# Conditioning of layers 1 to 3 moved from TensorE to VectorE and ScalarE in an eight-core flow-matching step

## The chip, the cores and the metric

One Trainium2 chip; the program runs on all 8 of its cores, each with its own share of the tokens and with no traffic between them. The metric is the device time in microseconds of the slowest core.

## The reference, cut to what matters

Four layers. Layers 0 and 2 mix by attention, layers 1 and 3 by a convolution module; each is followed by a squared-ReLU MLP. Ahead of all that, every layer computes six vectors of 1024 (shift, scale and gate, twice) from a conditioning vector:

```python
def adaln(cond, w, b):
    # cond (..., D) -> six (..., D) modulation vectors
    m = jax.nn.silu(cond) @ w + b
    return jnp.split(m, 6, axis=-1)

for l in range(DEPTH):
    sh1, sc1, g1, sh2, sc2, g2 = adaln(c, w_ada[l], b_ada[l])
    h = modulate(rms_norm(x, norm_g[l, 0]), sh1, sc1)
    y = na_latent(h, ...) if l % 2 == 0 else conv_module(h, ...)
    x = x + g1 * y
    h = modulate(rms_norm(x, norm_g[l, 1]), sh2, sc2)
    x = x + g2 * jnp.square(jax.nn.relu(h @ w_up[l])) @ w_down[l]
```

`w_ada[l]` is 1024 x 6144. A core has two conditioning vectors: that of its first 1024 tokens and that of the context (its last 512), so the conditioning is a product of a 1024 x 6144 matrix with two columns. It depends on no token and can be done at any time before its layer.

## The kernel before, in words

Each core holds 1536 tokens as three column tiles (t) of 512, with the 1024 features on 8 x 128 partitions. Weights stream through a **ring** of three slots of 1 MB in bf16 (2 MB in f32 in memory, converted by the transfer, which POOL issues at line 1470). A slot holds one piece: 1024 rows by 512 columns, or 2048 by 256 for `down`. `piece_plan` (line 22) and the calls of `take_piece` give the order of use; `drop_piece` writes down, behind the last product of a piece, a load of the piece three further on into the same slot. The load waits for that product.

A planner (`make_plan`, line 288) writes the whole order out by hand, one list of jobs per engine; the engine programs below it turn each job into waits and one instruction or a few. All lists are worked off in order. `p.tick` releases the jobs of the norms that are kept back, and `p.bank` hands out PSUM banks, the longest free first.

A conditioning piece (`ada_piece`, line 302) is a ring piece too: 12 to a layer. TensorE multiplies it with the two columns of silu(cond) in 32 small matmuls (line 965: four groups of 128 outputs, 8 steps each), and VectorE adds the bias into `mods` (line 1308). `coef` (line 1315) makes 1 + scale times the norm's gain of them. Layer 0's first 4 come at the start, 6 more in its attention, the last 2 behind the first up pieces of its MLP. Each later layer's 12 come in the MLP of the layer before it, one behind each up and each down piece as long as there are any.

The MLP (`mlp`, line 374) has two halves (hf). In each, four up pieces: per piece 3 tiles x 4 products of 8 matmuls (line 953) into a bank, then ScalarE's relu into one of three slots (line 1195), then VectorE's square into `hid` (line 1342). Then four down pieces: per piece 3 tiles x 2 products of 16 matmuls, then VectorE's gated residual (line 1336). A down product needs the squares of its tile from all four up pieces of that half. In the second half the sums of the next norm run beside the down pieces, the last two of which are held together. The order of the tiles in an up piece is (2, 0, 1) in layers 0 and 2 and (0, 1, 2) in layers 1 and 3; in a down piece always (0, 1, 2).

The tables of attention (736 KB each) and the cached keys and values of layer 2 are asked for by `attention_tables(l + 1)` in layer 1's MLP, behind its first up piece. Memory regions are shared: `big` holds `hid` and the relu slots in an MLP, and other things in attention and convolution.

Of the kernel before, what the change touches and what calls it, by code (L numbers as in the profile page):

```python
# [7 lines left out]
F32 = mybir.dt.float32  # L8
# [13 lines left out]
def piece_plan():  # L22
    plan = []
    for l in range(DEPTH):
        for j in range(12):
            plan.append(("ada", l, j))
        if l % 2 == 0:
            for j in range(4):
                plan.append(("qk", l, j))
            for j in range(2):  # L30
                plan.append(("v", l, j))
            for j in range(2):
                plan.append(("o", l, j))
        else:
            for j in range(4):
                plan.append(("pw1", l, j))
            for j in range(2):
                plan.append(("pw2", l, j))
        for hf in range(2):
            for j in range(4):  # L40
                plan.append(("up", l, hf * 4 + j))
            for j in range(4):
                plan.append(("down", l, hf * 4 + j))
    return plan
# [8 lines left out]
def build_wall(inp):  # L53
# [26 lines left out]
    return wall  # L80

# [206 lines left out]
def make_plan():  # L288
# [11 lines left out]
    ada = []  # L300

# [72 lines left out]
    def mlp(l, order):  # L374
        if l + 1 < DEPTH:
            ada.extend((l + 1, j) for j in range(12))
        for hf in range(2):
            for j in range(hf * 4, hf * 4 + 4):
                n = p.take_piece("up", l, j)
                for t in order:  # L380
                    p.want_normed(t)
                    for fc in range(4):
# [5 lines left out]
                        p.tick(8)  # L388
                p.drop_piece(n)
                ada_piece()  # L390
                if j == 0 and l % 2 == 1 and l + 1 < DEPTH:
                    attention_tables(l + 1)
# [3 lines left out]
            for j in range(hf * 4, hf * 4 + 4 - 2 * hf):  # L396
                n = p.take_piece("down", l, j)
                for t in range(NT):
                    for fc in range(2):
                        b = dense("down", l, j, fc, t, n, at["hid", l, hf * 4 + 3, 3, t])  # L400
                        residual("down", l, j, fc, t, (j % 4) * 2 + fc, 40, b, ctx, 2)
                        p.tick(3)
                p.drop_piece(n)
                ada_piece()
        last = [p.take_piece("down", l, j) for j in (6, 7)]
# [425 lines left out]
    assert p.pieces == NPIECE and not p.unfinished and not ada  # L831
# [15 lines left out]
def build_program():  # L847
    nc = bass.Bass("TRN2", target_bir_lowering=False)
    xT_d = nc.dram_tensor("xT", [D, TOK], F32, kind="ExternalInput").ap()
    wall_d = nc.dram_tensor("wall", [NPIECE, 128, 4096], F32, kind="ExternalInput").ap()  # L850
    vec_d = nc.dram_tensor("vecs", [128, NV], F32, kind="ExternalInput").ap()
# [16 lines left out]
    scond = nc.alloc_sbuf_tensor("scond", [128, 8, 2], BF16)  # L868
    cst = nc.alloc_sbuf_tensor("cst_s", [128, 32], BF16)
# [26 lines left out]
    hid = cut(big, 0, 16 * TOK * 2, BF16).rearrange("p (c t) -> p c t", c=16)  # L896
    relu_t = [cut(big, 49152 + 2048 * n, 2048, F32) for n in range(3)]
# [34 lines left out]
    n96 = 32 * NT  # L932

# [200 lines left out]
    def scalar_program(e, sems):  # L1134
        w = Waits(e, sems)
        for job in plan.todo["act"]:
            kind, key = job[0], job[1]
            if kind == "cond":
                w.wait_ge(*at["vecs",])
                e.activation(out=scond[:, :, :].rearrange("p c s -> p (c s)"), in_=V("cond", 16),  # L1140
                             func=AF.Silu).then_inc(sems["cond"], 1)
            elif kind == "sq":
# [148 lines left out]
    def vector_program(e, sems):  # L1291
        w = Waits(e, sems)
        for job in plan.todo["dve"]:
# [7 lines left out]
            elif kind == "mods":  # L1301
                l, j = key
                b = job[2]
                w.wait_ge(*at["ada", l, j])
                if l >= 2:
                    for t in range(NT):
                        w.wait_ge(*at["normed", l - 2, 1, 7, t])
                e.tensor_tensor(out=mods[l % 2][:, j * 4:(j + 1) * 4, :],
                                in0=ps[b][:, 0:8].rearrange("p (j s) -> p j s", s=2),
                                in1=V("bada", 4, l * 48 + j * 4).unsqueeze(2).to_broadcast([128, 4, 2]),  # L1310
                                op=ALU.add).then_inc(sems["mods"], 1)
            elif kind == "coef":
# [148 lines left out]
    def pool_program(e, sems):  # L1461
        w = Waits(e, sems)
        for job in plan.todo["pool"]:
            kind, key = job[0], job[1]
            if kind == "load":
                n = key[0]
                here, emptied = job[2:]
                if emptied:
                    w.wait_ge(*emptied)
                e.dma_start(out=ring[here][:, :], in_=wall_d[n],  # L1470
                            max_dma_last_dim=8192).then_inc(sems[f"ring{here}"], 16)
            elif kind == "k_out":
# [38 lines left out]
            elif kind == "pads":  # L1511
                i, n, side = key
                w.wait_ge(*job[2])
# [40 lines left out]
    def sync_program(e, sems):  # L1554
        w = Waits(e, sems)
        for job in plan.todo["sp"]:
# [3 lines left out]
            elif kind == "x":  # L1560
                e.dma_start(out=xT[:, :, 0:512],
                            in_=xT_d.rearrange("(c p) t -> p c t", p=128)[:, :, 0:512]).then_inc(sems["ld_x0"], 16)
            elif kind == "kv_store":
# [115 lines left out]
```

## Time and profile before

| | us |
|---|---|
| median of 3 runs (2491.89 to 2493.95) | 2493.66 |
| the profiled execution, its own time | 2497.78 |
| its span on the slowest core (core 6) | 2495.9 |
| spans of the 8 cores | 2471.4 to 2495.9 |
| TensorE busy, weight loads beside it | 2328.3, 1124.4 |
| VectorE busy | 1154.8 |
| ScalarE busy | 1010.2 |
| POOL busy | 266.2 |
| queue of POOL's transfers | 169.30 MB, 39.0% of 16 engines' span |

The span runs from the first to the last instruction of a core; the time of a run is a little longer. Matmuls overlap each other, so that the mean of one is no measure of its cost; the distance between the starts of two points in the timeline is. L953 is line 953 of the kernel. In the timeline each row has its start, its length, the engine and the line; a bracket gives the idle time before it and what ended that.

### The profile page before, as it was taken

The page shows a single profiled execution, that of the slowest core. Times are in us where ns is not written, and L with a number is a line of the kernel's source. Part 1 is how long each engine was busy: PE and PEld are TensorE (multiplying, and loading weights), DVE is VectorE, ACT ScalarE, POOL GpSimd, SP SyncE. Part 2 cuts the span into 40 slices and gives each one's busy share as a digit, 9 for nine tenths or more (in the row PEclk, how much of TensorE's full clock was granted, in tenths as well). Part 3 has the DMA queues.
Part 4 walks back from the last instruction along what each step waited for, and adds up shares of the span by engine and source line. Part 5 has one row for each costly group of instructions (what it writes and reads, how often), then busy time and mean ns, then how long its engine had stood idle before and what let it go on. Part 6 is the DMA issues. An engine that isn't in the chain of part 4 may idle for free.

```text
span 2495.9 us, 42231 instructions; the slowest of 8 cores (2471.4 to 2495.9 us)
## 1 busy us (share of the span) xinstructions
PE 2328.3 (93%) x15751; PEld 1124.4 (45%) x15980; DVE 1154.8 (46%) x1720; ACT 1010.2 (40%) x1527; POOL 266.2 (11%) x375
## 2 busy tenths in 40 slices
PE   2888989999999989999999998999999998999997
PEld 1344544444444534444444554444444454444443
DVE  1466765323236675323245776532332568532323
ACT  2455775203243575103243667630223546620324
POOL 2111100000001141000002110000000214000000
PEclk9899999999999999999999999999999998999999
DMA  9855814556624306555423452255551520222222
GB/s 183 167 107 120 141 33 77 96 99 102 102 44 87 64 18 108 108 102 102 85 40 117 109 119 47 47 95 97 101 102 34 97 58 24 51 51 51 51 51 102
DMA packets 73486, 211.43 MB, mean 85 GB/s; under 512 B 6844, under 2 KB 13116, under 8 KB 73288
## 3 DMA queue, kind: packets, MB, share of 16 engines
q0 software_dynamic: 48592, 169.30, 39.0%
q1 hardware_dynamic: 24696, 39.41, 4.7%
q8 instruction: 133, 2.18, 0.4%
q14 instruction: 65, 0.53, 0.1%
HBM read 331.68 MB, written 31.48 MB: 146 GB/s over the span
## 4 chain that ended last, share of the span: by engine, by line
PE 80%; DMA 6%; issue 5%; DVE 5%; ACT 4%; SPq 0%; DVEq 0%; ACTq 0%; POOL 0%; POOLq 0%
PE ps L953 59%; PE ps L1002 10%; DMA ring<-wall 4%; PE ps L1084 3%; PE ps L1035 2%; DVE scr L1366 2%; PE ps L976 2%; PE ps L1063 2%; PE ps L965 1%; PE ps L1066 1%; DMA xTs<-xT 1%; DVE big L1446 1%; ACT hTs L1186 1%; ACT scr L1222 1%; DVE xTs L1336 1%
## 5 line engine op out<-in xcount | busy, mean ns | idle before, releaser
L953 PE MATMUL ps<-hTs,ring 128*128 128x512 bf16 x4075 | 906.3, 380 | 20.7 <-ACT hTs L1186 6.8
L953 PE MATMUL ps<-big,ring 128*128 128x512 bf16 x3010 | 674.3, 380 | 7.8 <-DMA ring<-wall 4.1
L953 PEld LDWEIGHTS ps<-hTs,ring 128*128 128x128 bf16 x4160 | 405.4, 98 | 505.3 <-issue 27.1
L1195 ACT ACTIVATE big<-ps 128x512 f32<-128x512 f32 x384 | 228.0, 597 | 760.3 <-PE ps L953 756.8
L953 PEld LDWEIGHTS ps<-big,ring 128*128 128x128 bf16 x3072 | 299.5, 98 | 362.8 <-issue 6.7
L1336 DVE SCALAR_TENSOR_TENSOR xTs<-ps,mod,xTs 128x512 f32<-128x512 f32 x288 | 213.6, 748 | 527.2 <-PE ps L953 499.3
L1342 DVE TENSOR_TENSOR big<-big 128x512 bf16<-128x512 f32 x384 | 263.6, 692 | 402.4 <-ACT big L1195 402.4
L1470 POOL DMA_DIRECT2D ring<-wall x140 | 100.5, 718 | 1667.2 <-PE ps L953 1183.7
L1150 ACT ACTIVATE scr<-xTs 128x512 bf16<-128x512 f32 x200 | 121.4, 622 | 300.6 <-DVE xTs L1336 257.4
L1366 DVE SCALAR_TENSOR_TENSOR scr<-ps,vecs_s,scr 128x512 f32<-128x512 f32 (+1 forms) x320 | 194.8, 663 | 37.0 <-PE ps L1035 36.0
L1002 PE MATMUL ps<-hTs,ring 128*128 128x512 bf16 x729 | 183.4, 390 | 22.8 <-ACT hTs L1186 15.0
L1205 ACT ACTIVATE scr<-scr 128x1024 bf16<-128x1024 f32 (+1 forms) x160 | 147.0, 919 | 104.9 <-DVE scr L1366 104.9
L1327 DVE TENSOR_TENSOR scr<-xTs,ps 128x512 f32<-128x512 f32 x216 | 138.1, 681 | 45.7 <-ACT ps L1171 41.4
L1186 ACT ACTIVATE hTs<-scr,mod,coef 128x512 bf16<-128x512 f32 x192 | 141.0, 801 | 32.4 <-DVE scr L1327 32.4
L1063 PE MATMUL ps<-scr,big 128*64 128x256 bf16 (+3 forms) x1024 | 118.1, 274 | 2.6 <-ACT scr L1205 1.8
L1002 PEld LDWEIGHTS ps<-hTs,ring 128*128 128x128 bf16 x768 | 69.3, 99 | 110.4 <-issue 44.8
L1066 PE MATMUL ps<-scr,onesb 128*64 128x256 bf16 (+3 forms) x1024 | 113.4, 268 | 0.0
L976 PE MATMUL ps<-scr,onesb 128*128 128x512 bf16 x193 | 70.5, 387 | 36.5 <-ACT scr L1150 35.4
L1035 PE MATMUL ps<-big 64*128 64x256 bf16 (+3 forms) x1024 | 81.2, 265 | 22.7 <-DVE scr L1366 10.3
L1002 PE MATMUL ps<-ring,hTs 128*128 128x512 bf16 x362 | 92.0, 399 | 10.6 <-DMA ring<-wall 7.4
L1211 ACT ACTIVATE scr<-ps,vecs_s 128x1024 bf16<-128x1024 f32 x64 | 70.7, 1105 | 72.3 <-PE ps L1035 47.6
L1351 DVE COPY big<-ps 128x512 f32<-128x512 f32 x96 | 66.0, 687 | 72.2 <-PE ps L1002 62.0
(84 smaller groups left out, 1543.2 us busy)
## 6 DMA issues: line engine op xcount, KB each, us to landing
ring<-wall POOLq DMA_DIRECT2D x140, 1024.0 KB, 11.2
kTo<-big SPq DMA_DIRECT2D x48, 256.0 KB, 3.8
vo<-big SPq DMA_DIRECT2D x48, 256.0 KB, 2.2
scr<-tabs POOLq DMA_DIRECT2D x16, 736.0 KB, 9.5
yT<-scr SPq DMA_DIRECT2D x24, 256.0 KB, 2.2
xTs<-xT POOLq DMA_DIRECT2D x2, 2048.0 KB, 28.7
scr<-big SPq DMA_DIRECT2D x64, 54.0 KB, 6.8
scr<-big POOLq DMA_DIRECT2D x64, 54.0 KB, 6.4
```

The source lines that it names most:

```text
L953: ins = e.matmul(ps[b], lhsT=wv[:, kc, fc * fw:(fc + 1) * fw], rhs=src[:, kc, t * 512:(t + 1) * 512], start=(kc == 0), stop=(kc == nk - 1))
L1002: ins = e.matmul(ps[b], lhsT=lhsT, rhs=rhs, start=(kc == 0), stop=(kc == 7))
L1035: ins = e.matmul(ps[b + par][:, o:o + n], lhsT=lhsT, rhs=q[pb:pb + 64, q0:q0 + n], start=(ent is st["ent"][0]), stop=True, skip_group_chec ...
L1063: e.matmul(ps[b][64 * par:64 * par + 64, c0:c0 + n], lhsT=src[:, c, h * 64:(h + 1) * 64], rhs=pt[:, par, o:o + n], start=first, stop=True, ...
L1066: ins = e.matmul(ps[b][64 * par:64 * par + 64, 256 + c0:256 + c0 + n], lhsT=ones_b[:, 0:64], rhs=pt[:, par, o:o + n], start=False, stop=Tr ...
L1186: e.activation(out=hT[:, c, t * 512:(t + 1) * 512], in_=ntmp[m % 3][:, :], func=AF.Identity, scale=coefs[l % 2][:, k, c, s_:s_ + 1], bias= ...
L1195: e.activation(out=relu_t[u % 3][:, :], in_=ps[b], func=AF.Relu).then_inc(sems["relu"], 1)
L1205: e.activation(out=pT[k % 4][:, :, 0:n], in_=zb[z % 2][:, :, 0:n], func=AF.Exp).then_inc(sems["probs"], 1)
L1327: e.tensor_tensor(out=ntmp[m % 3][:, :], in0=xs(c, t), in1=ps[b], op=ALU.mult).then_inc(sems["norm_mul"], 1)
L1336: e.scalar_tensor_tensor(out=out, in0=in0, scalar=mods[l % 2][:, g0 + fch, s_:s_ + 1], in1=out, op0=ALU.mult, op1=ALU.add).then_inc(sems[" ...
L1342: e.tensor_tensor(out=hid[:, (j % 4) * 4 + fc, t * 512:(t + 1) * 512], in0=relu_t[u % 3][:, :], in1=relu_t[u % 3][:, :], op=ALU.mult).then ...
L1366: e.scalar_tensor_tensor(out=zb[z % 2][:, :, o:o + n], in0=two[:, :, o:o + n], scalar=V("gate", 1, c * 4 + blk), in1=tab[hp % 2][:, :, o0: ...
```

## The change

The 36 conditioning pieces of layers 1 to 3 leave the ring. Their weights come transposed, with the outputs on the partitions, as 24 **halves** per layer (256 outputs each, two chunks of 128 x 1024, 0.5 MB in bf16) into two slots in `big` that are free in an MLP. For each chunk and each of the two conditioning vectors, VectorE multiplies 128 x 1024 weights with silu(cond), laid out on every partition, into an f32 buffer (one of two), and ScalarE copies the buffer onto itself and writes the sum of each row. These 96 **rows** per layer are placed in the plan of the MLP ahead of that layer: from the thirteenth up product on, three to every four up products, and one or two to a down product of the first half. SP brings cond in by a broadcast once, and ScalarE makes its silu after the tenth up product of layer 0. The tables of layer 2 are asked for behind the first down piece. The space for descriptors is halved, to 8 KB of a partition, which the new buffers take.

```diff
@@ piece_plan
-        for j in range(12):
+        for j in range(12 if l == 0 else 0):
             plan.append(("ada", l, j))
@@ new in make_plan
+    halves = []
+    rows = []
+    unsummed = []
+
+    def ada_begin(l):
+        room = ("products", p.count["products"])
+        if l == 1:
+            p.add("sp", "ld_cond", "cond_rows", (), room, by=16)
+        halves.extend((l, h) for h in range(24))
+        rows.extend((l, h, c, s_) for h in range(24) for c in range(2) for s_ in range(2))
+        for _ in range(2):
+            ada_load(room)
+
+    def ada_load(room):
+        if halves:
+            l, h = halves.pop(0)
+            p.add("pool", f"ld_ada{h % 2}", "ada_load", (l, h), room, by=16)
+
+    def ada_rows(count):
+        for _ in range(count):
+            if not rows:
+                return
+            l, h, c, s_ = rows.pop(0)
+            r = p.turn("ada_row")
+            p.add("dve", "ada_mul", "ada_mul", (l, h, c, s_), r)
+            p.n["ada_row_at", r] = (l, h, c, s_)
+            if c == 1 and s_ == 1 and h + 2 < 24:
+                ada_load(None)
+            ada_sums()
+            unsummed.append((l, h, c, s_, r))
+
+    def ada_sums():
+        if unsummed:
+            l, h, c, s_, r = unsummed.pop(0)
+            p.add("act", "ada_sum", "ada_sum", (l, h, c, s_), r)
+            if (h % 2, c, s_) == (1, 1, 1):
+                p.add("dve", "mods", "mods", (l, h // 2), None)
+                if h in (7, 19):
+                    p.add("dve", "mods", "coef", (l, h // 12))
@@ mlp
-            ada.extend((l + 1, j) for j in range(12))
+            ada_begin(l + 1)
+        done = 0
...
                         p.tick(8)
+                        done += 1
+                        if l == 0 and done == 10:
+                            p.add("act", "cond_rows", "silu_rows", ())
+                        if done > 12:
+                            ada_rows(1 if done % 4 else 0)
                 p.drop_piece(n)
                 ada_piece()
-                if j == 0 and l % 2 == 1 and l + 1 < DEPTH:
-                    attention_tables(l + 1)
...
                         p.tick(3)
+                        ada_rows(0 if hf else 2 if fc else 1)
                 p.drop_piece(n)
                 ada_piece()
+                if j == 0 and l % 2 == 1 and l + 1 < DEPTH:
+                    attention_tables(l + 1)
+        assert not rows
+        ada_sums()
@@ build_program
-    nc = bass.Bass("TRN2", target_bir_lowering=False)
+    nc = bass.Bass("TRN2", target_bir_lowering=False, dynamic_dma_scratch_size=8192)
...
+    scond_r = nc.alloc_sbuf_tensor("scond_r", [128, 2, D], BF16)
+    ada_first = nc.alloc_sbuf_tensor("ada_first", [128, D], F32)
+    ada_acc = nc.alloc_sbuf_tensor("ada_acc", [128, 2, 4, 2], F32)
...
+    ada_w = [cut(big, 55296 + 4096 * n, 4096, BF16).rearrange("p (c k) -> p c k", c=2) for n in range(2)]
+    ada_p = [ada_first[:, :], cut(big, 63488, 4096, F32)]
+    cond_r = cut(big, 63488, 8192, F32)
@@ scalar_program
+            elif kind == "silu_rows":
+                w.wait_ge(*at["cond_rows",])
+                e.activation(out=scond_r[:, :, :].rearrange("p s k -> p (s k)"), in_=cond_r[:, :],
+                             func=AF.Silu).then_inc(sems["cond_rows"], 1)
+            elif kind == "ada_sum":
+                l, h, c, s_ = key
+                r = job[2]
+                j = h // 2
+                w.wait_ge(*at["ada_mul", l, h, c, s_])
+                if (h % 2, c, s_) == (0, 0, 0) and j >= 2:
+                    w.wait_ge(*at["mods", l, j - 2])
+                e.activation(out=ada_p[r % 2], in_=ada_p[r % 2], func=AF.Copy,
+                             accum_out=ada_acc[:, j % 2, 2 * (h % 2) + c, s_:s_ + 1]).then_inc(sems["ada_sum"], 1)
@@ vector_program, mods: of layers 1 to 3 its input is ada_acc in place of a bank
+                if l:
+                    w.wait_ge(*at["ada_sum", l, 2 * j + 1, 1, 1])
+                    source = ada_acc[:, j % 2, :, :]
...
+            elif kind == "ada_mul":
+                l, h, c, s_ = key
+                r = job[2]
+                w.wait_ge(*at["ada_load", l, h])
+                w.wait_ge(*at["silu_rows",])
+                if ("ada_row_at", r - 2) in slot:
+                    w.wait_ge(*at[("ada_sum",) + slot["ada_row_at", r - 2]])
+                e.tensor_tensor(out=ada_p[r % 2], in0=ada_w[h % 2][:, c, :], in1=scond_r[:, s_, :],
+                                op=ALU.mult).then_inc(sems["ada_mul"], 1)
@@ pool_program
+            elif kind == "ada_load":
+                l, h = key
+                if job[2]:
+                    w.wait_ge(*job[2])
+                if l % 2 and job[2]:
+                    for stored in kv_last[l // 2]:
+                        w.wait_ge(*stored)
+                if h >= 2:
+                    w.wait_ge(*at["ada_mul", l, h - 2, 1, 1])
+                e.dma_start(out=ada_w[h % 2].rearrange("p c k -> p (c k)"), in_=wada_d[(l - 1) * 24 + h],
+                            max_dma_last_dim=8192).then_inc(sems[f"ld_ada{h % 2}"], 16)
@@ pool_program, pads of the convolution
+                w.wait_ge(*at["mods", 2 * i + 1, 11])
@@ sync_program
+            elif kind == "cond_rows":
+                w.wait_ge(*job[2])
+                for stored in kv_last[0]:
+                    w.wait_ge(*stored)
+                e.dma_start(out=cond_r[:, :], in_=cond_d.partition_broadcast(128)).then_inc(sems["ld_cond"], 16)
```

## Rows read from the trace of the kernel before

**Rows 1.** The page: busy time of each engine, and the chain by line

```profile
PE 2328.3 (93%) x15751; PEld 1124.4 (45%) x15980; DVE 1154.8 (46%) x1720; ACT 1010.2 (40%) x1527; POOL 266.2 (11%) x375
...
PE ps L953 59%; PE ps L1002 10%; DMA ring<-wall 4%; PE ps L1084 3%; PE ps L1035 2%; DVE scr L1366 2%; PE ps L976 2%; PE ps L1063 2%; PE ps L965 1%; PE ps L1066 1%; DMA xTs<-xT 1%; DVE big L1446 1%; ACT hTs L1186 1%; ACT scr L1222 1%; DVE xTs L1336 1%
```

**Rows 2.** Groups by form, line 965 (count; busy us, mean ns; idle before)

```profile
L965 PE MATMUL ps<-scond,ring 128*128 128x2 bf16 x1536 | 45.6, 163 | 21.1 <-DMA ring<-wall 19.4 <-DVE big L1299 1.6
```

**Rows 3.** Timeline of TensorE, first up stage of layer 0 (start, length in us)

```profile
430.07 0.94 PE L965 MATMUL ps<-scond,ring 128*128 128x2 bf16 x32
...
451.60 0.94 PE L965 MATMUL ps<-scond,ring 128*128 128x2 bf16 x32
```

**Rows 4.** Timeline of VectorE, first up stage of layer 3

```profile
2166.31 0.69 DVE L1342 TENSOR_TENSOR big<-big 128x512 bf16<-128x512 f32 x1 [0.95 <-ACT big L1195]
...
2199.12 0.69 DVE L1342 TENSOR_TENSOR big<-big 128x512 bf16<-128x512 f32 x1 [1.04 <-ACT big L1195]
```

**Rows 5.** Timeline of TensorE and POOL, last down stage of layer 0

```profile
679.68 7.29 PE L953 MATMUL ps<-big,ring 128*128 128x512 bf16 x32
...
703.12 8.80 PE L953 MATMUL ps<-big,ring 128*128 128x512 bf16 x32 [4.12 <-DMA ring<-wall]
...
691.56 1.43 POOL L1470 DMA_DIRECT2D ring<-wall  x2 [21.47 <-PE ps L976]
```

**Rows 6.** Timeline of TensorE and POOL, first up stage of layer 1

```profile
1010.73 0.94 PE L965 MATMUL ps<-scond,ring 128*128 128x2 bf16 x32
...
1038.04 0.94 PE L965 MATMUL ps<-scond,ring 128*128 128x2 bf16 x32
...
968.40 1.50 POOL L1470 DMA_DIRECT2D ring<-wall  x2 [23.10 <-PE ps L953]
...
972.20 0.74 POOL L1503 DMA_DIRECT2D scr<-tabs  x1
...
992.23 0.72 POOL L1470 DMA_DIRECT2D ring<-wall  x1 [1.59 <-PE ps L953]
```

**Rows 7.** Transfers issued at 1233, 409, 970, 972, 992 us; last, whole span: us to landing

```profile
ring<-wall POOLq DMA_DIRECT2D x1, 1024.0 KB, 8.1
...
ring<-wall POOLq DMA_DIRECT2D x1, 1024.0 KB, 11.0
...
ring<-wall POOLq DMA_DIRECT2D x1, 1024.0 KB, 15.9
...
scr<-tabs POOLq DMA_DIRECT2D x1, 736.0 KB, 31.6
...
ring<-wall POOLq DMA_DIRECT2D x1, 1024.0 KB, 22.0
...
big<-stats SPq DMA_DIRECT2D x4, 512.0 KB, 3.8
```

**Rows 8.** Groups by form: the nearest durations (mean ns behind the busy time)

```profile
L1342 DVE TENSOR_TENSOR big<-big 128x512 bf16<-128x512 f32 x384 | 263.6, 692 | 402.4 <-ACT big L1195 402.4
L1195 ACT ACTIVATE big<-ps 128x512 f32<-128x512 f32 x384 | 228.0, 597 | 760.3 <-PE ps L953 756.8 <-DVE big L1342 3.4
L1336 DVE SCALAR_TENSOR_TENSOR xTs<-ps,mod,xTs 128x512 f32<-128x512 f32 x288 | 213.6, 748 | 527.2 <-PE ps L953 499.3 <-PE ps L1002 19.1 <-remote 8.8
...
L1205 ACT ACTIVATE scr<-scr 128x1024 bf16<-128x1024 f32 x128 | 134.0, 1047 | 104.9 <-DVE scr L1366 104.9
...
L1405 DVE TENSOR_TENSOR scr<-cst_s,wr 128x1152 bf16<-128x1152 bf16 x48 | 63.2, 1350 | 0.0
...
L1446 DVE TENSOR_TENSOR big<-big 128x512 f32<-128x512 f32 x18 | 21.6, 1200 | 0.0
...
L1140 ACT ACT_TABLE_LOAD x1 | 1.3, 1283 | 4.3 <-DMA vecs_s<-vecs 4.3
...
L1257 ACT ACTIVATE asked<-vecs_s 128x1 f32<-128x1 f32 x2 | 0.4, 203 | 0.0
```

**Rows 9.** Spans and granted clocks of the cores: the second slowest

```profile
core 3: 2490.7 us, clock 0.983
```

More of the change, by code:

```diff
@@ L80, in build_wall, with build_wada @@
     return wall
+def build_wada(inp):
+    w = np.stack([np.asarray(inp["w_ada"][l], np.float32).T for l in range(1, DEPTH)])
+    w = w.reshape(DEPTH - 1, 24, 2, 128, D).transpose(0, 1, 3, 2, 4)
+    return np.ascontiguousarray(w).reshape((DEPTH - 1) * 24, 128, 2 * D)
 VOFF = {}
@@ L830, in make_plan @@
     p.flush()
-    assert p.pieces == NPIECE and not p.unfinished and not ada
+    assert p.pieces == NPIECE and not p.unfinished and not ada and not rows and not halves
     return p
@@ L847, in build_program @@
 def build_program():
-    nc = bass.Bass("TRN2", target_bir_lowering=False)
+    nc = bass.Bass("TRN2", target_bir_lowering=False, dynamic_dma_scratch_size=8192)
     xT_d = nc.dram_tensor("xT", [D, TOK], F32, kind="ExternalInput").ap()
     wall_d = nc.dram_tensor("wall", [NPIECE, 128, 4096], F32, kind="ExternalInput").ap()
+    wada_d = nc.dram_tensor("wada", [(DEPTH - 1) * 24, 128, 2 * D], F32, kind="ExternalInput").ap()
+    cond_d = nc.dram_tensor("cond", [2 * D], F32, kind="ExternalInput").ap()
     vec_d = nc.dram_tensor("vecs", [128, NV], F32, kind="ExternalInput").ap()
@@ L932, in build_program @@
     n96 = 32 * NT
+    kv_last = [[at["kv_store", 48 * (i + 1) - 1 - m] for m in range(4)] for i in range(2)]
     def tensor_program(e, sems):
@@ L1307, in vector_program @@
                         w.wait_ge(*at["normed", l - 2, 1, 7, t])
+                if l:
+                    w.wait_ge(*at["ada_sum", l, 2 * j + 1, 1, 1])
+                    source = ada_acc[:, j % 2, :, :]
+                else:
+                    w.wait_ge(*at["ada", l, j])
+                    source = ps[b][:, 0:8].rearrange("p (j s) -> p j s", s=2)
                 e.tensor_tensor(out=mods[l % 2][:, j * 4:(j + 1) * 4, :],
-                                in0=ps[b][:, 0:8].rearrange("p (j s) -> p j s", s=2),
+                                in0=source,
                                 in1=V("bada", 4, l * 48 + j * 4).unsqueeze(2).to_broadcast([128, 4, 2]),
                                 op=ALU.add).then_inc(sems["mods"], 1)
+            elif kind == "ada_mul":
[7 more added lines that the diff above has]
+                                op=ALU.mult).then_inc(sems["ada_mul"], 1)
             elif kind == "coef":
@@ L1624 @@
     wall = build_wall(inp)
+    wada = build_wada(inp)
     xp = inp["x_prompt"].astype(np.float32, copy=False)
@@ L1647 @@
         m = {"xT": np.ascontiguousarray(x.T), "wall": wall, "vecs": build_vecs(inp, sb),
+             "wada": wada, "cond": np.concatenate([inp["c"][sb] if sb is not None else inp["c_ctx"], inp["c_ctx"]]).astype(
+                 np.float32),
              "tabs": tabs if sb is not None else no_tabs, "ctab": ctab, "cst": cst}
```

1 line of the change is left out of this document (removed).

## The prediction

> **What bounds the kernel now.** I read the busy times first, then the chain that ended last: TensorE is busy 93% of the span, VectorE 46%, ScalarE 40%, and 59% of the span lies on the chain in the dense products of line 953 alone [rows 1]. So a cover on another engine is cheap, and time comes off the end only where TensorE issues less or stops waiting. The groups by form show the work that leaves: 1536 matmuls of 2 columns on line 965 [rows 2], 32 to a piece, hence 48 pieces. Their mean of 163 ns is pipelined and says little; the price of a piece has to come from the distance between its neighbours in the timeline.
>
> Then three stretches of the timeline. In the up stage of layer 0 one piece begins at 430.07 and the next at 451.60 [rows 3], 21.53 us with twelve dense products between. In layer 3, where there are none, VectorE's squares follow TensorE's products at a fixed pace: 19 steps from 2166.31 to 2199.12 [rows 4], 1.727 us each, so 20.72 for twelve. The piece costs 0.8.
>
> The other two stretches are waits for weights. At the end of layer 0 TensorE stands 4.12 us for a ring load and restarts slowly: the next 32 matmuls take 8.80 us where 32 took 7.29 shortly before [rows 5]. Together 5.6 us. In layer 1 one distance from piece to piece is 27.31 us (1010.73 to 1038.04) [rows 6] against 21.53: 5.8 us.
>
> **The change part by part.**
> *TensorE.* Layer 0 keeps its 12 pieces; 36 go: 36 x 0.80 = **28.8 us**, all on the bounding engine.
>
> *The ring.* Three slots are loaded in order of use, and a conditioning piece takes a slot for 0.8 us of use. At the end of layer 0 two of layer 1's pieces sit between the down pieces, because layer 0's last two pieces were still being done in its MLP; so the load of down piece 7 is asked for only when down 5 ends, 8 us before its use (691.56 [rows 5]; the two products of down piece 6 come first, 7.3 us), against 11.0 for the first of a pair to land [rows 7]. Without them it is asked for when down 4 ends, 22 us earlier: **5.6 us** go. In layer 1 the tables and cached keys and values (2 x 736 + 2 x 512 KB) are issued behind up piece 0, the ring load asked for at 992.23 lands 22.0 us later [rows 6, 7], at 1014.2, for a use right behind the piece of 1010.73, and half the ring holds conditioning. After the change they follow down piece 0, and a ring load asked for behind them is due two whole pieces, 41 us, later: **5.8 us** go. The wait at the start of layer 2's attention (a v piece asked for when layer 1 ends) has no conditioning ahead of it and stays, as do those of layer 0's attention.
>
> *VectorE.* 288 products of 128x1024, bf16 in, f32 out. Nearest by length and by inputs are 692 ns for 512 and 1350 for 1152 [rows 8]: 1.03 ns per further element, so 1.22 us at 1024. Bounds: 0.69, the whole time of a row half as long, and 2.40, the pace of the subtraction that takes 1200 ns for 512 [rows 8]. In an up stage three come to every four dense products: 4 x 0.69 + 3 x 1.22 = 6.42 us in 4 x 1.727 = 6.91. In down there are 1.5 to a product: 0.75 + 1.83 = 2.58 in 3.45. Both fit, up with 7% to spare. 27 rows come in the first up stage, 36 in the first down, 33 in the second up: all 96 before the second down, whose norm would have suffered. Cost 0; the cover is TensorE's 8 banks and 3 relu slots, some 14 us in an up stage, less at its end, where the first down product needs a square finished four products (6.9 us) earlier.
>
> *ScalarE.* 288 copies with a sum. The nearest row is 1047 ns for 1024 elements, above it that plus a 203 ns single-column instruction for a separate read of the sum [rows 8], and below it nothing cheaper is likely. At 1.25: 4 x 0.60 + 3 x 1.25 = 6.15 in 6.91. Cost 0. A sum stands one row behind its product, so it holds a relu for at most one product. The one silu over 2048 elements is 2 x 1.05 plus a table load of 1.28, 3.4 us, after ten products (17 us into the MLP), with a reload at the next norm. Banks for 5 x 1.73 = 8.6 us cover it. Its 1 MB of input comes over SP's own queue beside a pair of ring loads. In equal shares it is down like the second of a pair, after 16.6 us, just in time, and the pair up to 8.5 later (both worked out below): the second of them, up piece 1, is asked for 21.5 us ahead of its use, 4.9 more than the pair takes now, so TensorE would wait 3.6. But a broadcast of 512 KB on that queue landed in 3.8 us [rows 7], and what twice that would add, 4 to 8 us, is mostly inside the 4.9. I take 0, with 3.6 as the far end.
>
> *POOL and the queues.* 36 loads of 1 MB become 72 of 0.5 MB, with the same bytes, and cond adds 1 MB once. Only POOL's own instructions grow. A lone ring load lands in 8.1 us; of a pair the first takes 11.0 and the second 15.9 from 0.75 later, so both are down after 16.6 [rows 7]: 8.5 for a further MB, 4.3 for a half. A half asked for right behind a ring load lands after 8.1 + 4.3 = 12.4; it is due when four rows of the other half are done, 9.2 us in either stage. So VectorE can stand 3.2 us, and only where a half is asked for in the 3.2 us behind a ring load, which a third of them are. The 0.49 to spare in four products gives 1.5 back in a piece, and banks and relu slots hold the other 1.7. I take 0.
>
> The Trainium skill speaks against small transfers: DMA: Bandwidth & Descriptors, section Measured, wants at least 1 MiB in each, and its section on the anatomy of one DMA puts a fixed 2.0 us on each, with bytes / 436e3 besides. By that fit (an estimate) a ring load's 2.1 MB of reading and a half's 1.05 together need 9.2 us, so VectorE would not stand at all and the rival of the late halves would have no price; the rows are slower, and I stay with them.
>
> After down piece 0 of layer 1 comes the hard moment: one ring load and 2.5 MB of tables ahead of a half. The second table landed 31.6 us after its issue at 972.20, 35.4 after that of the pair ahead of it at 968.40 [rows 6, 7]; with one ring load less 27, and with the half 31. The half is asked for 3 to 12 us after the ring load and due 9.2 later: VectorE stands 10 to 19 us. POOL's queue stands too, because the next half's load waits for the product and the next ring load is behind it: 19 + 8.1 against 41. Eight banks of 3.45 us, 27.6, cover VectorE, and it regains 0.87 per product over the 18 left. Cost 0; without that cover, 19.
>
> *At nothing:* the descriptor space halved (POOL issues two loads in 1.50 us without standing [rows 6]); the pads' new wait, met in the MLP before; mods reading a sum in place of a bank.
>
> **Sum**: 28.8 + 5.6 + 5.8 = 40.2. The profiled execution took 2497.78 (span 2495.9) and would take 2457.6; it lies 4.1 above the median, 2493.66, which becomes 2453.5. I say **2454**. The next slowest core, 2490.7 [rows 9], ends at 2461.9 on the 28.8 alone, so the slowest is not held up by a core that lacks the waits.
>
> **The rivals.**
> *The waits stay.* Only the 28.8 comes, because the loads that were late are late elsewhere: 2465. For it: the wait at layer 2's attention and those in layer 0's show a ring that is late without any conditioning piece near. Against: the order of loads, by which each piece has 41 us.
> *Halves come late.* The net 1.7 us on all of 7 up pieces in each of 3 layers are 36; with half of them hit, 18: 2472, and with the tables' 19 on top 2491. Against: the banks.
> *VectorE becomes the bound.* The product goes at the pace of the 1200 ns row: 4 x 0.69 + 3 x 2.40 = 9.96 for 6.91, 3.05 too much in each of 9 + 11 groups of a layer's up stages, and 0.9 on 24 down products: 83 us a layer, less 14 covered, x 3 = 206; 2494 - 40 + 206 = 2660, **slower**. It decides from (40.2 / 3 + 14) / 20 = 1.37 over a group's 6.91, a product of 1.84 us. For it: both inputs lie in SBUF, as in that row. Against: that row runs beside GpSimd arithmetic, and there is none in an MLP; the squares with two SBUF inputs hold 692 ns [rows 8] while POOL issues DMAs.
> The Trainium skill has the same rule, in SBUF — State Buffer, section Who interferes with whom: a VectorE instruction with two SBUF inputs contends with a GpSimd instruction that reads SBUF, and with nothing else. By it this rival falls.
> *More gain.* If a piece costs its whole 0.94 and the gaps, 1.02: 8 us more, 2446.
> *It does nothing:* the pieces were hidden. The distances of 21.53 and 20.72 exclude it nearly.
>
> **How the numbers follow.** Forecast 0.50, waits stay 0.20, halves late 0.14 (0.01 of it at 2491), more gain 0.07, VectorE (or ScalarE past 1.50 us a sum, the same way) 0.07, nothing 0.02. Range: 2444 (more gain, less 2) to 2480 (halves late, with the silu's 3.6 and some of the tables' wait). A difference of 0.2%, 5 us, is what measurement can tell. Faster 0.90, same 0.03 (nothing, and that 0.01), slower 0.07.
>
> **What would show it.** Right: line 965 has 384 matmuls; the distance between up pieces is 20.7; the product is near 1.22 us and the sum under 1.3; no ring wait on TensorE near the ends of layer 0 or in layer 1's up stage; VectorE idle in down piece 1 of layer 1 for a half, with TensorE busy. Wrong: relus waited for by TensorE in an up stage, a product over 1.4 us, or a granted clock lower in the MLPs than now.

## The result and the profile after

Median 2457.77 us against 2493.28 for the kernel before; ratio of the runs 0.9857, 95% interval 0.9843 to 0.9872, so 35.6 us less (32 to 39). One of the four executions took 2836.71 us, with four cores at a granted clock of 0.82 to 0.83 in place of 0.98 to 0.99; the ratios, here and below, leave such executions out, the medians do not. The other three took 2455.67 to 2459.26. The prediction was 2454, between 2444 and 2480, from which the median misses by 3.8 and these three by 1.7 to 5.3. The profiled execution took 2459.26 us with a span of 2457.7 on core 5; the cores lie between 2443.3 and 2457.7.

The page of the kernel after, busy time of each engine and the chain by line, beside [rows 1] (line 1015 is the 953 of before, 1027 the 965, 1399 the new product, 1215 the new sum):

```profile
PE 2319.0 (94%) x14828; PEld 1094.9 (45%) x14828; DVE 1469.0 (60%) x2008; ACT 1323.7 (54%) x2106; POOL 278.8 (11%) x411
...
PE ps L1015 60%; PE ps L1064 12%; DMA ring<-wall 3%; PE ps L1146 3%; PE ps L1097 2%; PE ps L1125 2%; PE ps L1038 2%; PE ps L1128 2%; DVE scr L1455 2%; DMA xTs<-xT 1%; ACT hTs L1261 1%; DVE xTs L1425 1%; DMA scr<-big 1%; DVE big L1535 1%; PE ps L1182 0%
```

VectorE works 314 us more and ScalarE 313 us more, and TensorE still makes the chain. The groups by form (core 5) answer to [rows 2] and to the durations taken from [rows 8]:

```profile
L1027 PE MATMUL ps<-scond,ring 128*128 128x2 bf16 x384 | 11.7, 164 | 19.1 <-DMA ring<-wall 17.5 <-DVE big L1374 1.6
L1399 DVE TENSOR_TENSOR ada_first<-big,scond_r 128x1024 f32<-128x1024 bf16 x144 | 175.5, 1219 | 21.9 <-DMA big<-wada 21.3 <-ACT big L1215 0.6
L1399 DVE TENSOR_TENSOR big<-big,scond_r 128x1024 f32<-128x1024 bf16 x144 | 175.5, 1219 | 0.0
L1215 ACT ACTIVATE ada_first<-ada_first 128x1024 f32<-128x1024 f32 x144 | 152.2, 1057 | 94.6 <-DVE ada_first L1399 73.8 <-DVE mod L1388 18.4
L1215 ACT ACTIVATION_READ_ACCUMULATOR big<-big 128x1 f32 x144 | 27.3, 189 | 0.0
```

384 small matmuls are left, the product takes 1.219 us (1.22 was estimated) and the sum 1.057 + 0.189 = 1.25 (1.25). The whole idle time of VectorE for a half is 21.3 us.

The timeline of TensorE on core 6, the same that is shown before, gives the stages of layer 0's MLP:

```profile
467.17 5.13 PE L1015 MATMUL ps<-big,ring 128*128 128x512 bf16 x22
...
550.05 6.21 PE L1015 MATMUL ps<-hTs,ring 128*128 128x512 bf16 x27
...
632.93 1.24 PE L1015 MATMUL ps<-big,ring 128*128 128x512 bf16 x5
```

The first down stage starts at 467.17 and ends at 550.05, 82.88 us; the second up stage takes 82.88 too. The same starts before were 474.13, 560.21 and 646.29, 86.08 a stage. That is 3.20 for four pieces, 0.80 each, and 82.88 is four times 20.72: TensorE does not wait anywhere in them. In layers 1 and 2 three stages lose four pieces each; in layer 0 the four stages lose two, four, four and two. Either way it is twelve pieces to a layer, 9.6 us.

The gain on each core falls into two parts, ahead of layer 0's MLP (where the change does nothing) and behind it, measured on the timeline from the first up product to the last matmul:

| core | start of layer 0's MLP, before / after | from there, before / after | less |
|---|---|---|---|
| 0 | 381.3 / 383.8 | 2096.4 / 2060.7 | 35.6 |
| 1 | 375.7 / 380.6 | 2084.5 / 2056.9 | 27.6 |
| 2 | 377.1 / 387.3 | 2085.0 / 2054.6 | 30.4 |
| 3 | 382.9 / 376.0 | 2096.7 / 2056.7 | 40.0 |
| 4 | 375.7 / 379.1 | 2087.3 / 2059.5 | 27.8 |
| 5 | 381.0 / 384.3 | 2097.7 / 2063.0 | 34.7 |
| 6 | 387.0 / 381.8 | 2097.9 / 2059.9 | 38.0 |
| 7 | 383.7 / 378.9 | 2085.9 / 2056.1 | 29.8 |

Cores 0, 3, 5 and 6 were those that waited over 3 us for the ring at the end of layer 0, and they alone waited for it in layer 1's up stage: cores 0 and 6 for 3.55 and 3.21 us, cores 3 and 5 for 1.37 and 1.14. They gain 37 on the mean, the others 29. The start, 376 to 387, moves by as much from run to run, and by 0.9 us on the mean of the cores between these two.

Three things are new. The first was forecast: VectorE stands for a half behind the tables, in the first down stage of layer 1. Timeline of POOL and VectorE, and the windows of two stages (us; busy time of PE, PEld, DVE, ACT, POOL; granted clock; DMA share; GB/s), core 5:

```profile
1038.87 0.71 POOL L1559 DMA_DIRECT2D ring<-wall  x1
1039.57 0.73 POOL L1603 DMA_DIRECT2D scr<-tabs  x1
...
1047.59 0.57 POOL L1570 DMA_DIRECT2D big<-wada  x1 [4.96 <-DVE big L1399]
...
1072.47 1.23 DVE L1399 TENSOR_TENSOR ada_first<-big,scond_r 128x1024 f32<-128x1024 bf16 x1 [15.08 <-DMA big<-wada]
```

```profile
1014.00:1096.00 82.00, 82.00 (x381) 37.18 (x380) 52.96 (x61) 36.88 (x66) 10.20 (x16) 1.00 0.77 124
1097.00:1179.00 82.00, 82.00 (x382) 37.18 (x380) 73.78 (x92) 64.83 (x121) 7.09 (x12) 1.00 0.65 110
```

The half is asked for 8.7 us behind the ring load and lands 33.5 behind it (31 was worked out). That is 15.08 us of standing, in the third down piece, and TensorE is busy 82.00 of 82.00. In the up stage VectorE is busy 90% and TensorE again all the time.

The second was not priced. Timeline of ScalarE and TensorE at the end of layer 0, core 5:

```profile
699.20 1.28 ACT L1240 ACT_TABLE_LOAD   x1
...
706.43 0.38 PE L1038 MATMUL ps<-scr,onesb 128*128 128x512 bf16 x1 [1.55 <-ACT scr L1225]
```

The silu of the conditioning put another table into ScalarE, so the norm's logarithm reloads its own in a place where TensorE waits for the squares queued behind it. The stage takes 89.8 us there and 88.4 at the end of layer 2, where no table is loaded.

The third is a wait that grew. At the start of layer 2's attention core 5 waits for the ring:

```profile
1280.22 8.41 PE L1064 MATMUL ps<-ring,hTs 128*128 128x512 bf16 x32 [4.56 <-DMA ring<-wall]
```

It was 3.09 us there before. Over 1 us wait five cores before and seven after, and the stretch from layer 1's second down stage to layer 2's MLP is 380.4 us before and 381.3 after on the mean of the cores.

### The profile page after: what moved, and what is told of

The parts are those of the page before. It is cut to its first block, busy times and chain, and to the rows that moved or that the text cites. A ratio compares the mean times of both kernels' runs of the same rounds, so it can differ in the third digit from the quotient of the medians.

```text
span 2457.7 us, 41660 instructions; the slowest of 8 cores (2443.3 to 2457.7 us)
## 1 busy us (share of the span) xinstructions
PE 2319.0 (94%) x14828; PEld 1094.9 (45%) x14828; DVE 1469.0 (60%) x2008; ACT 1323.7 (54%) x2106; POOL 278.8 (11%) x411
## 4 chain that ended last, share of the span: by engine, by line
PE 84%; DMA 5%; DVE 4%; ACT 3%; issue 3%; SPq 0%; POOL 0%; DVEq 0%; ACTq 0%; POOLq 0%
PE ps L1015 60%; PE ps L1064 12%; DMA ring<-wall 3%; PE ps L1146 3%; PE ps L1097 2%; PE ps L1125 2%; PE ps L1038 2%; PE ps L1128 2%; DVE scr L1455 2%; DMA xTs<-xT 1%; ACT hTs L1261 1%; DVE xTs L1425 1%; DMA scr<-big 1%; DVE big L1535 1%; PE ps L1182 0%
## 5 line engine op out<-in xcount | busy, mean ns | idle before, releaser
L1015 PE MATMUL ps<-hTs,ring 128*128 128x512 bf16 x4160 | 910.3, 379 | 13.4 <-ACT hTs L1261 7.6
L1064 PE MATMUL ps<-hTs,ring 128*128 128x512 bf16 x768 | 193.8, 393 | 15.6 <-ACT hTs L1261 8.4
L1215 ACT ACTIVATE ada_first<-ada_first 128x1024 f32<-128x1024 f32 x144 | 152.2, 1057 | 94.6 <-DVE ada_first L1399 73.8
L1559 POOL DMA_DIRECT2D ring<-wall x104 | 74.5, 717 | 1086.0 <-PE ps L1015 518.7
L1215 ACT ACTIVATE big<-big 128x1024 f32<-128x1024 f32 x144 | 152.2, 1057 | 76.4 <-DVE big L1399 73.4
L1399 DVE TENSOR_TENSOR ada_first<-big,scond_r 128x1024 f32<-128x1024 bf16 x144 | 175.5, 1219 | 21.9 <-DMA big<-wada 21.3
L1399 DVE TENSOR_TENSOR big<-big,scond_r 128x1024 f32<-128x1024 bf16 x144 | 175.5, 1219 | 0.0
```

What stands on the lines that cost most here:

```text
L1015: ins = e.matmul(ps[b], lhsT=wv[:, kc, fc * fw:(fc + 1) * fw], rhs=src[:, kc, t * 512:(t + 1) * 512], start=(kc == 0), stop=(kc == nk - 1))
L1064: ins = e.matmul(ps[b], lhsT=lhsT, rhs=rhs, start=(kc == 0), stop=(kc == 7))
L1215: e.activation(out=ada_p[r % 2], in_=ada_p[r % 2], func=AF.Copy, accum_out=ada_acc[:, j % 2, 2 * (h % 2) + c, s_:s_ + 1]).then_inc(sems["a ...
L1399: e.tensor_tensor(out=ada_p[r % 2], in0=ada_w[h % 2][:, c, :], in1=scond_r[:, s_, :], op=ALU.mult).then_inc(sems["ada_mul"], 1)
```

## The experiments

All are timed against the kernel before; unless a sentence says otherwise, rows are of the slowest core. Stages are measured as above. Experiments 1 to 4, 5 to 8 and 9 to 11 ran on three different chips, on which the median of the kernel before was 2493.5, 2495.5 and 2498.5; so ratios compare across them, and medians only roughly.

**1. The tables moved, nothing else.** In the kernel before:

```diff
@@ mlp, up pieces
-                if j == 0 and l % 2 == 1 and l + 1 < DEPTH:
-                    attention_tables(l + 1)
@@ mlp, down pieces
                 p.drop_piece(n)
                 ada_piece()
+                if j == 0 and l % 2 == 1 and l + 1 < DEPTH:
+                    attention_tables(l + 1)
```

> The kernel before with one part of the change alone: layer 2's tables asked for behind the first down piece of layer 1 in place of the first up piece. Theory (the ring is late because conditioning pieces take its slots): the wait of layer 1's up stage goes, but a ring load behind the tables is still due only some 21 us later, so a wait of like size comes in the down stage; 2489 to 2494 us, a wait for the ring on TensorE in layer 1's first down stage. Rival (the tables' place alone is the cure): no such wait, 5.8 us less, about 2488.

Ratio 0.9999 (0.9981 to 1.0017), median 2493.93. The timeline of core 7, first down stage of layer 1:

```profile
1092.03 0.94 PE L965 MATMUL ps<-scond,ring 128*128 128x2 bf16 x32
1095.87 4.42 PE L953 MATMUL ps<-big,ring 128*128 128x512 bf16 x12 [2.90 <-DMA ring<-wall]
```

The wait has moved with the tables, and the up stage has none on any core: the down stage is 89.5, 91.1, 89.5 and 90.8 us on cores 0, 2, 5 and 7, 86.1 to 86.3 on the others. The place of the tables is not the cause; what the ring holds when they come is.

**2. Fewer products, same ring.** In the kernel before, seven of eight steps of every sum are left out for layers 1 to 3, so that their conditioning is only a part of what it should be:

```diff
-                    for kc in range(8):
+                    for kc in range(1 if key[0] else 8):
...
-                                       rhs=scond[:, kc, :], start=(kc == 0), stop=(kc == 7))
+                                       rhs=scond[:, kc, :], start=(kc == 0), stop=(kc == (0 if key[0] else 7)))
```

> The kernel before, with 28 of the 32 small matmuls of each conditioning piece of layers 1 to 3 left out (one of eight steps of each sum is kept); every piece still passes through the ring. Theory (a piece costs TensorE 0.80 us, all of it on the bounding engine): 36 x 0.80 x 7/8 = 25.2 us less, about 2468, with both waits for the ring as before. Rival (the pieces were hidden, and what the change gives is the ring's): no change, 2493.

Ratio 0.9902 (0.9866 to 0.9937), 24.4 us less; 25.2 was expected. Timeline of core 1, a down stage:

```profile
490.12 0.24 PE L965 MATMUL ps<-scond,ring 128*128 128x2 bf16 x4
490.22 20.88 PE L953 MATMUL ps<-big,ring 128*128 128x512 bf16 x96
510.94 0.24 PE L965 MATMUL ps<-scond,ring 128*128 128x2 bf16 x4
```

From piece to piece it is 20.82 now, and a stage of four is 83.28 where it was 86.08: 0.70 per piece, seven eighths of 0.80. The price scales with the matmuls left out. Both waits are still there: 1.6 to 3.1 us on every core at the end of layer 0, and up to 5.1 in layer 1's up stage. So they come of the pieces' place in the ring and not of their matmuls.

**3. Half the descriptor space.**

```diff
-    nc = bass.Bass("TRN2", target_bir_lowering=False)
+    nc = bass.Bass("TRN2", target_bir_lowering=False, dynamic_dma_scratch_size=8192)
```

> The kernel before with the descriptor space halved, nothing else. Theory: no change, 2493 us, POOL issues a pair of ring loads in 1.50 us as before. Rival (the queue runs full): POOL stands at an issue, and the time rises by some us.

Ratio 0.9998 (0.9975 to 1.0022). POOL's issues of a ring load take 0.72 us each, as before. It costs nothing that these runs can tell.

**4. The tables back in the changed kernel.** The edit of experiment 1 in reverse, in the changed kernel.

> The changed kernel with the tables of layer 2 asked for behind the first up piece of layer 1, as before. Theory (the ring has 41 us without conditioning in it; the halves now stand behind the tables, and VectorE with them, in a stage where it has only 7% to spare): no wait of TensorE for the ring, VectorE stands 10 to 19 us for a half, and TensorE waits 0 to 10 us for banks or at the first down product; 2458 to 2468 us. Rival (the tables alone made the ring late): the wait for the ring of 3 us returns in the up stage, and the time is 2462.

Ratio 0.9846 (0.9804 to 0.9889), median 2458.83. Timeline of VectorE, core 4, in the up stage where the tables now are:

```profile
983.24 1.23 DVE L1399 TENSOR_TENSOR ada_first<-big,scond_r 128x1024 f32<-128x1024 bf16 x1 [11.17 <-DMA big<-wada]
```

VectorE stands 11.17 us, TensorE waits neither for the ring nor for a bank, and on all eight cores the two stages behind take 82.9 or 82.7, as in the changed kernel. With conditioning out of the ring the tables can be at either place; that part of the change brings nothing of its own. Experiments 1, 2 and 4 together assign the wait of layer 1 to the ring's contents: with the pieces in the ring it is there at either place of the tables, and with hardly any matmuls; without them it is at neither place.

**5. A faster product.** In the changed kernel the product goes to a bf16 buffer:

```diff
+    ada_q = [cut(big, 63488 + 2048 * n, 2048, BF16) for n in range(2)]
...
-                e.tensor_tensor(out=ada_p[r % 2], in0=ada_w[h % 2][:, c, :], in1=scond_r[:, s_, :],
+                e.tensor_tensor(out=ada_q[r % 2], in0=ada_w[h % 2][:, c, :], in1=scond_r[:, s_, :],
```

(and the sum reads it).

> The changed kernel with the 288 products written in bf16 in place of f32, so that every operand of them has 16 bits. The Trainium skill (VectorE: DVE Perf Modes, section What auto-detection actually checks) gives two results per cycle there. The product falls from 1.22 us to about 0.69, the sum stays at 1.06 plus 0.19. Theory (VectorE's load is covered by TensorE): VectorE 150 us less busy, and the time within 3 us of the changed kernel's, 2457.8. Rival (VectorE at 93% of the up stages holds TensorE up): 5 us less or more, 2453 or below.

The groups by form:

```profile
L1400 DVE TENSOR_TENSOR big<-big,scond_r 128x1024 bf16<-128x1024 bf16 x288 | 194.8, 685 | 22.0 <-DMA big<-wada 21.4
```

685 ns in place of 1219. The Trainium skill (VectorE: DVE Perf Modes, section What auto-detection actually checks) says that the engine takes a mode of twice the rate if every tensor is 16-bit with a step of one; by that rule, the trace agrees. Ratio 0.9853 (0.9836 to 0.9870), median 2458.88: 156 us less of VectorE and the same time. VectorE's load in the changed kernel is covered whole.

**6. More work in each row.** The first 320 columns are multiplied once more, into the same buffer:

```diff
+                e.tensor_tensor(out=ada_p[r % 2][:, 0:320], in0=ada_w[h % 2][:, c, 0:320], in1=scond_r[:, s_, 0:320],
+                                op=ALU.mult).then_inc(sems["ada_x"], 1)
+                w.wait_ge("ada_x", r + 1)
                 e.tensor_tensor(out=ada_p[r % 2], in0=ada_w[h % 2][:, c, :], in1=scond_r[:, s_, :],
```

> The changed kernel; ahead of each product the first 320 of its 1024 columns are multiplied once more into the same buffer, with a semaphore between. A row then costs VectorE about 1.22 + 0.49 + 0.05 = 1.76 us. By the prediction's working the break-even with the kernel before is 1.84, and the loss against the changed kernel is (4 x 0.69 + 3 x 1.76 - 6.91) x 20 - 14 = 8.6 us a layer, 26 in all: 2484. TensorE then waits for relus late in the up stages and at the first down product. Rival (banks cover more than 14 us a layer): under 10 us slower, below 2468.

Ratio 1.0034 (1.0016 to 1.0053), median 2506.65: slower than the kernel before, and by the ratios 44 us above the changed one, where 26 was expected. Timeline of core 7:

```profile
645.26 4.92 PE L1016 MATMUL ps<-big,ring 128*128 128x512 bf16 x15 [6.45 <-DVE big L1435]
```

```profile
1088.65 0.49 DVE L1400 TENSOR_TENSOR ada_first<-big,scond_r 128x320 f32<-128x320 bf16 x1 [16.32 <-DMA big<-wada]
```

The working held for the up stages of layers 0 and 2 and failed behind the tables. On core 7, in layer 0 the first up stage is 2.7 us longer than in the changed kernel and the second 6.6, TensorE waiting for a square at the first down product; with 9.9 and 12.1 too much in them (1.10 on 9 and 11 groups, at the 1.75 us that a row takes), 7.2 and 5.5 are covered, the 7 a stage of the prediction. But a down product now takes 0.75 + 1.5 x 1.76 = 3.39 of VectorE in 3.45. The standing of 16.32 us behind the tables is not made good any more, and layer 1's second up stage takes 100.1 us in place of 82.9. On the mean of the cores the 44 us are 8.4 and 8.2 in the up stages of layers 0 and 2 (8.6 expected), 16.3 in layer 1's second up stage, and some 12 in the down stages and at the start of layer 2's attention, which the working had at nothing and no run takes apart.

**7. The product twice.** As in 6, with all 1024 columns.

> The same with all 1024 columns multiplied twice, 2.5 us of VectorE a row. By the same working 3.35 us too much in each of 20 groups and 1.05 on 24 down products of a layer, less 14: 78 us a layer, 234 in all, 2692, slower than the kernel before. Rival (a covered engine costs nothing even then): 2458.

Ratio 1.0840 (1.0813 to 1.0866), median 2705.3; 2692 was expected. Windows of core 1, from 480 to 560 us, nearly all of it layer 0's first down stage:

```profile
480.00:560.00 80.00, 72.47 (x327) 32.38 (x328) 77.09 (x80) 33.70 (x60) 5.87 (x10) 0.94 0.45 80
```

VectorE is busy 96% here and TensorE 91%: the bound has changed over. The up stages show it more: the second of layer 0 takes 138 us in place of 82.9.

**8. Rows at once.** In the changed kernel:

```diff
-                        if done > 12:
+                        if done > (12 if l == 0 else 0):
```

> The changed kernel with the rows of the MLPs of layers 1 and 2 beginning at the first up product in place of the thirteenth (layer 0's keep their place, since cond is not there yet). Theory (the late start matters: the first halves land some 12 us after they are asked for, VectorE stands for them with the norm's multiplications behind it, and TensorE waits for the normed tiles): 5 to 12 us more in each of two MLPs, 2468 to 2480. Rival (banks cover that as well): no change, 2458.

Ratio 0.9980 (0.9968 to 0.9991), median 2490.07: by the ratios 31 us lost, more than the 10 to 24 expected. Timelines of VectorE and TensorE, core 2, at the start of layer 1's MLP:

```profile
948.41 1.23 DVE L1399 TENSOR_TENSOR ada_first<-big,scond_r 128x1024 f32<-128x1024 bf16 x1 [13.14 <-DMA big<-wada]
...
950.15 5.20 DVE L1416 TENSOR_TENSOR scr<-xTs,ps 128x512 f32<-128x512 f32 x8
```

```profile
956.93 8.38 PE L1015 MATMUL ps<-hTs,ring 128*128 128x512 bf16 x27 [11.33 <-ACT hTs L1261]
```

VectorE stands 13.14 us for the first half, the eight multiplications of the norm come behind it, and TensorE stands 11.33 for the last normed tile. In layer 2 TensorE stands 14.90, and the first up stage takes 100.4 us on that core in place of 83.8. Banks cover a square or a relu that is late; they don't cover a tile that TensorE must read. The clause "rows begin late" of the change is worth as much as all the pieces it removes (28.8).

**9 to 11. The changed kernel again, and two edits of it.** The first asks for the norm's table in advance, the second gives a ring slot back earlier:

```diff
@@ mlp, up
+                        if l == 0 and done == 12:
+                            p.add("act", "asked", "ask_ln", (-1,))
@@ mlp, the last two down pieces (second edit)
                     p.tick(4)
-        for n in last:
-            p.drop_piece(n)
+                if t == NT - 1:
+                    p.drop_piece(last[j - 6])
```

> The changed kernel as it is, beside the next two. 2458 us; TensorE waits 1.5 us for a square near 704 us, at the norm behind the table load of 1.28.

> The changed kernel with a logarithm of one column on ScalarE two up products behind the silu, so that the table that the next norm needs is loaded under cover. Theory (the new wait of 1.55 us at the end of layer 0 is that load): no ACT_TABLE_LOAD of the norm near 700 us, the wait shrinks to 0.2 us or less as at the ends of the other layers, and the last stage of layer 0 from 89.8 to about 88.4 us; 1.4 us less in all, 2456.5, which the times alone can hardly show. Rival (the wait is VectorE's or a square's own): it stays.

> The same, and of the last two down pieces of an MLP, which are held together, the first is given back behind its own last product in place of the other's, 7.3 us earlier. Theory (the ring wait of 3 to 4.6 us at the start of layer 2's attention is a v piece asked for too late): the wait goes, with its slow restart some 5 to 6 us; the norm sums keep their place. 2450 to 2452, the fastest of all. Rival (transfers there are bound by bandwidth, as two ring loads are then in flight at once): the wait shrinks by less than half.

| | ratio (95% interval) | median | mean of the cores, from layer 0's MLP on |
|---|---|---|---|
| unchanged | 0.9855 (0.9841 to 0.9869) | 2460.08 | 2060.1 |
| table ahead | 0.9852 (0.9834 to 0.9871) | 2460.04 | 2056.7 |
| table and slot | 0.9832 (0.9815 to 0.9850) | 2456.12 | 2053.8 |

Timeline of ScalarE, table ahead, core 0:

```profile
409.08 1.28 ACT L1334 ACT_TABLE_LOAD   x1
...
700.58 0.67 ACT L1242 ACTIVATE scr<-ps,vecs_s 128x512 f32<-128x512 f32 x1
```

The load is at 409 us, none stands before the logarithm at 700, the wait is gone and the last stage of layer 0 is 88.35 us on every core, 1.4 less. The unchanged kernel has the load, the wait (1.54 to 1.56 us) and 89.8 on every core, so the load is the cause. In the times this is not to be seen, and of the 3.4 us by which the means of the cores differ it explains only 1.4. With the slot as well, the timeline of TensorE at the start of layer 2's attention (core 3), and before it that of the unchanged one (core 1):

```profile
1284.40 8.35 PE L1064 MATMUL ps<-ring,hTs 128*128 128x512 bf16 x32 [3.99 <-DMA ring<-wall]
```

```profile
1276.66 7.07 PE L1066 MATMUL ps<-ring,hTs 128*128 128x512 bf16 x32
```

The 32 matmuls on the v piece start without a wait and take 7.07. The second up stage's end to layer 2's MLP, 379.3 to 384.0 us on the eight cores of the unchanged one, is 377.7 to 378.8, with no wait for the ring left on any core. That is about 4 us on the mean of the cores, where 5 to 6 was expected. The median is 4 us below the unchanged kernel's, where 6 to 8 was expected. The intervals of the three ratios overlap, so that the times alone do not prove the last kernel faster than the changed one; the stages on all eight cores do show where it saves.

## Why the prediction came out as it did

*The pieces of TensorE, 28.8.* Right: 3.20 per four pieces in every stage without a wait (the first up stage of layer 2, which opens behind a norm, lost 3.8), and experiment 2 takes seven eighths of it away with the matmuls alone.

*The two waits of the ring, 5.6 and 5.8.* They went. The reason given, slots filled with conditioning, is shown for layer 1 by experiments 1, 2 and 4. For layer 0 experiment 2 shows that the matmuls of the pieces are not the cause, and no trace of the changed kernel has the wait; no experiment undid the slots there alone.

What the waits cost the slowest core was sized on one core. 5.6 and 5.8 are right for core 6. At the second wait only core 0 paid as much (5.75); cores 3 and 5 paid 1.5 and 1.3, and the other four nothing. The prediction took core 3, the next slowest, at the 28.8 alone, had it end at 2461.9, and concluded that it does not hold the others up. By its own numbers that core would then have been the slowest, as core 6 comes to 2455.7. It did not happen because core 3 had waits as well, and gained 40.0.

The slow restart of which the prediction speaks is TensorE's clock. Core 3 and core 1 of the kernel before, at the end of layer 0 (below each row a window of 3 us around its start; the granted clock is the third number from the end):

```profile
698.38 6.55 PE L953 MATMUL ps<-big,ring 128*128 128x512 bf16 x16 [3.34 <-DMA ring<-wall]
698.00:701.00 3.00, 2.62 (x7) 0.98 (x8) 0.00 (x0) 0.00 (x0) 0.00 (x0) 0.50 1.00 202
...
689.58 3.61 PE L953 MATMUL ps<-big,ring 128*128 128x512 bf16 x16 [1.84 <-DMA ring<-wall]
689.00:692.00 3.00, 2.42 (x12) 1.15 (x13) 0.00 (x0) 0.16 (x1) 0.00 (x0) 1.00 1.08 217
```

Behind 3.34 us of standing the granted clock is 0.50, the lower of the two levels (1.2 in place of 2.4 GHz), and 16 matmuls take 6.55 us in place of 3.62: a wait of 3.3 us cost 6.3. Behind 1.84 us it is 1.00, and the wait cost what it shows.

The rival that the waits stay somewhere else, a fifth of the chances, came in small. The stretch with the wait at the start of layer 2's attention is 380.1 to 380.9 us on the mean of the cores in the four kernels with the pieces in the ring, and 381.3 to 382.2 in the six without them in which nothing else touches it: about 1 us of the gain goes there. Why was not tried.

*VectorE and ScalarE at nothing.* Right: the durations were within 0.01 us of the estimates, and experiment 5 shows that VectorE could be 156 us less busy for nothing. The rival of VectorE as the bound was sound as a mechanism, and its condition did not hold. Its break-even, 1.84 us a row, was put too high: 1.76 is already slower than the kernel before (experiment 6). The working counted the up stages rightly. It left out that the tables' 15 us are made good only as long as a down product leaves VectorE time, and had the stages behind the up stages at nothing, where 12 us were lost.

*The halves.* For one of them VectorE stands 15.08 us, inside the 10 to 19 forecast, with TensorE busy throughout. It was to come in down piece 1 and came in the piece after it. Over the whole span VectorE waits 21.3 us for halves. The prediction let a third of them be up to 3.2 late; only three others were, and come to 6 together.

*The silu.* Here a step failed. The change part prices the first table load and the silu at 3.4 us (they took 1.28 and 1.91), and names "a reload at the next norm" without a price. The reload is 1.28 us, the banks do not cover it, because TensorE waits there for squares and not for a bank, and it costs 1.4 (experiment 10). The input of 1 MB, with 3.6 as the far end, cost nothing: it landed in 6.8 us and no up piece waited.

*The rest of the 3.8 by which the median misses.* Part of it is luck of the draw. The sum was made on core 6, which happened to start its MLP at 387.0, and its own gain from there was 38.0 against 40.2 - 1.4 = 38.8. The slowest core after is core 5. It gained 34.7 there, as its wait at layer 2's attention grew, and it started 3.3 us later than before. Layer 0's attention waits for the ring by different amounts in each run, and the slowest of eight cores carries that. Why the same cores in pairs start late in one run and early in another was not tried.

## What to carry to other kernels

Price small matmuls by the distance between their neighbours in the timeline, with and without them; a busy time or a mean per instruction gives neither 0.80 us a piece nor what a piece does to a prefetch ring. Work moved to an idle engine is free only as long as nothing that TensorE reads stands behind it in that engine's queue: the same rows cost 31 us when they began twelve products earlier in two of the three layers. Between "fits with 7% to spare" and "slower than before" lay half a microsecond a row here. The largest single loss was not in the stages whose margin had been worked out, but behind the one in which a late transfer had been made good.

A sum made on the slowest core gives the new time only if the next slowest cores are worked out too, and a wait is priced with the clock behind it.

## What the runs showed of the hardware

A sum written by a ScalarE instruction is an instruction of its own, 0.19 us behind each copy of 1.06. The same VectorE product of 1024 elements took 1.219 us with an f32 result and 0.685 with a bf16 one. What a wait of TensorE cost beyond its own length went by the clock granted behind it: nothing behind 1.84 us (granted clock 1.00), 1.3 us behind the 3.99 of experiment 9 (0.50 in the first 3 us, 1.00 after; 32 matmuls in 8.35 us in place of 7.07), 2.9 behind 3.34 (0.50 in the first 6 us). The longer wait was not the dearer one. A table load of ScalarE took 1.28 us, and the next activation began right behind it. Each of the 288 VectorE products took 1.21 to 1.23 us while POOL issued transfers: no contention was to be seen in an MLP.
